# First tile's output projection split, and one modulation product placed earlier, in a two-layer trunk kernel

### What does this kernel compute?

```python
def token_mixers(h, ...):
    u = h @ w_in
    ya = conformer_conv(ua, ...)
    yb = hyena(ub, short_w, short_b, kf, hy_d)      # the long convolution, order 2
    yc = fourier_mix(uc)
    yd = attend(q, k, v)
    y = jnp.concatenate([ya, yb, yc, yd], axis=-1) @ w_out

def hyena(u, ...):
    ...
    for o, gate in enumerate((x1, x2)):
        zf = jnp.fft.rfft(z, n=2 * L, axis=1)
        y = jnp.fft.irfft(zf * kf[None, :, o, :], n=2 * L, axis=1)[:, :L]
        z = gate * (y + hy_d[o] * z)

def trunk_layer(x, mods, ...):
    sh1, sc1, g1, sh2, sc2, g2 = mods
    h = rmsnorm(x, n1) * (1 + sc1) + sh1
    y, k, v = token_mixers(h, ...)
    x = x + g1 * y
    h = rmsnorm(x, n2) * (1 + sc2) + sh2
    x = x + g2 * hier_moe(h, ...)
```

### What does the change do?

The first order now takes five modulation pieces (two before its inverse transform) and the second three; the loads follow. In the second order, ahead of the inverse transform, tile 0's first column half takes its products with chunks 0, 1, 4 and 5. After the last inverse transform come that half's chunks 6 and 7 and six chunks of the second half, and only then the wait for the long convolution; chunks 2 and 3 close both halves. Tile 0 uses PSUM banks 0 and 2 in place of 4 and 6, and a transposed modulation row moves from bank 2 to bank 7.

```diff
--- before.py
+++ after.py
@@ -697,11 +697,11 @@
                 sp.wait_ge(hy_u, nth(l, hy_u, 7))
                 spectra(l, 0)
                 out_unit(l, 3)
-                ada_piece(26 + 16 * l)
-                ada_piece(27 + 16 * l)
+                for p in range(26, 29):
+                    ada_piece(p + 16 * l)
                 sp.wait_ge(hy_y, nth(l, hy_y, 3))
                 spectra(l, 1)
-                for p in range(28, 32):
+                for p in range(29, 32):
                     ada_piece(p + 16 * l)
                 sp.wait_ge(hy_y, nth(l, hy_y, 6))
                 gate_rows(l, g1b)
@@ -993,7 +993,7 @@
                     pe.wait_ge(mods_ok, nth(l, mods_ok, (0, 4, 6)[b]))
                 for q in range(4):
                     if b == 0:
-                        last = tr(ps[:, (4, 2)[l], q * P:(q + 1) * P], adarow_l[l if b else 0][:, q * P:(q + 1) * P], ident)
+                        last = tr(ps[:, (4, 7)[l], q * P:(q + 1) * P], adarow_l[l if b else 0][:, q * P:(q + 1) * P], ident)
                     else:
                         r = 64 if b == 1 else 0
                         last = tr(ps[:, 5, 64 * q:64 * q + 64], adarow_l[l if b else 0][r:r + 64, q * P:(q + 1) * P], ident[r:r + 64, r:r + 64])
@@ -1312,6 +1312,17 @@
                     last.then_inc(at_pv, 1)
                     hyena_tile(i + 1, 4, KC)
 
+                wo = [wbuf(OUT_U + j, 2, D) for j in range(4)]
+
+                def out_products(t, h, chunks, first, last):
+
+                    bank = (0, 2)[h] if t == 0 else (4, 6)[h]
+                    for k in chunks:
+                        done = mm(ps[:, bank, :], yT[:, k, t * P:(t + 1) * P], wo[k // 2][:, k % 2, h * HALF:(h + 1) * HALF],
+                                  start=(first and k == chunks[0]), stop=(last and k == chunks[-1]))
+                    if last:
+                        done.then_inc(wo_mm, 1)
+
                 pe.wait_ge(yd_ok, nth(l, yd_ok, NT))
                 pe.wait_ge(hy_uc, nth(l, hy_uc, 6))
                 for o in range(2):
@@ -1322,7 +1333,7 @@
                             bank, col = (c, t * P) if t < 4 else (2 + c, 0)
                             last = tr(ps[:, bank, col:col + P], u[c][:, of_tile(t)], ident)
                         last.then_inc(hy_zt, 1)
-                    ada(24 + 16 * l + 4 * o)
+                    ada(24 + 16 * l + 5 * o)
                     pe.wait_ge(hy_z, nth(l, hy_z, 2 * (o + 1)))
 
                     for q in range(2):
@@ -1337,7 +1348,15 @@
                                               fwd_s[:, 2 * e + t, q * CH + f * P:q * CH + (f + 1) * P], zs[:, 2 * e + t, :],
                                               start=(t == 0), stop=(t == 1))
                             last.then_inc(hy_fz, 1)
-                    ada(25 + 16 * l + 4 * o)
+                    ada(25 + 16 * l + 5 * o)
+                    if o == 0:
+                        ada(26 + 16 * l)
+                    else:
+                        pe.wait_ge(hy_ez, nth(l, hy_ez, 4))
+                        pe.wait_ge(ya_ok, nth(l, ya_ok, 4))
+                        for j in (0, 2):
+                            pe.wait_ge(w_full[j], w_count(l, OUT_U + j))
+                        out_products(0, 0, (0, 1, 4, 5), True, False)
 
                     for c in range(2):
                         for e in range(2):
@@ -1351,13 +1370,14 @@
                             last = mm(ps[:, (4, 3)[c], 0:P], yspec[:, q, 4, c * P:(c + 1) * P], inv_p[:, q, :],
                                       start=(q == 0), stop=(q == 1))
                         last.then_inc(hy_inv, 1)
-                        ada(26 + 16 * l + 4 * o + c)
-
+                        if o == 0 or c == 0:
+                            ada(27 + 16 * l + 4 * o + c)
+
+                pe.wait_ge(w_full[3], w_count(l, OUT_U + 3))
+                out_products(0, 0, (6, 7), False, False)
+                out_products(0, 1, (0, 1, 4, 5, 6, 7), True, False)
                 pe.wait_ge(hy_zn, nth(l, hy_zn, 4))
-                pe.wait_ge(ya_ok, nth(l, ya_ok, 4))
-                for j in range(4):
-                    pe.wait_ge(w_full[j], w_count(l, OUT_U + j))
-                wo = [wbuf(OUT_U + j, 2, D) for j in range(4)]
+                pe.wait_ge(w_full[1], w_count(l, OUT_U + 1))
 
                 def router(t):
 
@@ -1397,13 +1417,9 @@
                 for t in range(NT):
                     for h in range(2):
                         n = 2 * t + h
-                        if n >= 2:
+                        if n >= 4:
                             pe.wait_ge(x_mid, nth(l, x_mid, 2 * (n - 2) + 1))
-                        for k in range(KC):
-                            last = mm(ps[:, (4, 6)[n % 2], :], yT[:, k, t * P:(t + 1) * P],
-                                      wo[k // 2][:, k % 2, h * HALF:(h + 1) * HALF], start=(k == 0), stop=(k == KC - 1))
-                            if k == KC - 1:
-                                last.then_inc(wo_mm, 1)
+                        out_products(t, h, range(KC) if t else (2, 3), t > 0, True)
                         if l and n == 0:
                             ada_columns(1, 2)
                         if h == 0 and t >= 1:
@@ -1936,7 +1952,7 @@
                     gate_row(l, b)
                 dve.wait_ge(ada_t, 3 * l + b + 2)
                 if b == 0:
-                    src = ps[:, (4, 2)[l], :].rearrange("p (q j r) -> p j q r", q=4, j=4)
+                    src = ps[:, (4, 7)[l], :].rearrange("p (q j r) -> p j q r", q=4, j=4)
                     for part in range(2):
                         add_bias(l, part, part, src[:, 2 * part:2 * part + 2, :, 0:2])
                 else:
@@ -2198,7 +2214,7 @@
                     g = 0 if t < 4 else 1
                     cols = slice(HALF * h, HALF * h + HALF)
                     dve.wait_ge(wo_mm, nth(l, wo_mm, n + 1))
-                    V.tensor_tensor(rtmp[:, h, :], ps[:, (4, 6)[n % 2], :], g1b[:, g, cols], ALU.mult).then_inc(x_mid, 1)
+                    V.tensor_tensor(rtmp[:, h, :], ps[:, (4, 6)[h] if t else (0, 2)[h], :], g1b[:, g, cols], ALU.mult).then_inc(x_mid, 1)
                     dve.wait_ge(x_mid, nth(l, x_mid, 2 * n + 1))
                     V.tensor_tensor(X[:, t, cols], X[:, t, cols], rtmp[:, h, :], ALU.add).then_inc(x_mid, 1)
```

### What does the profiler show before the change?

One profiled execution on the slowest core, in us unless ns is written; L12 is line 12 of the kernel. 1 busy time (PEld: TensorE's weight loads), 2 busy tenths in 40 slices (PEclk: granted clock), 3 DMA queues, 4 the chain that ended last, 5 costly groups with the idle time before them and its releaser, 6 DMA issues.

```text
span 1462.6 us, 17916 instructions
## 1 busy us (share of the span) xinstructions
PE 1258.9 (86%) x6924; PEld 743.8 (51%) x6924; DVE 696.6 (48%) x1544; ACT 330.7 (23%) x663; POOL 259.1 (18%) x265
## 2 busy tenths in 40 slices
PE   3899998978998879999887989898799988898770
PEld 1456474455455434656443866544555554454440
DVE  3326466456245455464333287553744534344335
ACT  4411125310233112111113311442013411111112
POOL 4210110000101223333330017100000022333220
PEclk9999999998999989999998999999899999999996
DMA  9757430144406999999998450203450489999985
GB/s 353 271 177 262 173 112 19 39 144 159 163 29 226 374 340 397 399 411 387 391 418 338 185 201 22 91 29 121 181 230 29 164 339 417 418 416 418 418 322 221
DMA packets 74679, 358.57 MB, mean 245 GB/s; under 512 B 13325, under 2 KB 22411, under 8 KB 39400
## 3 DMA queue, kind: packets, MB, share of 16 engines
q1 hardware_dynamic: 59164, 324.39, 57.1%
q0 software_dynamic: 12704, 22.03, 4.1%
q10 hardware_dynamic: 2732, 11.08, 1.9%
HBM read 340.36 MB, written 31.23 MB: 254 GB/s over the span
## 4 chain that ended last, share of the span: by engine, by line
PE 62%; DMA 15%; DVE 13%; issue 3%; ACT 3%; SPq 2%; POOL 1%; ACTq 0%; POOLq 0%; DVEq 0%
PE ps L1403 9%; PE ps L1462 7%; PE ps L1477 6%; DMA hT<-in_exp_up 5%; PE ps L1243 5%; DMA work<-h_scratch,tabs 4%; PE ps L1204 3%; PE ps L1113 2%; DMA ring<-in_ada_w 2%; PE ps L985 2%; PE ps L1336 2%; PE ps L1175 2%; PE ps L1150 2%; PE ps L1076 2%; PE ps L1038 1%
## 5 line engine op out<-in xcount | busy, mean ns | idle before, releaser
L1462 PE MATMUL ps<-ring,work 128*64 128x256 f32 x1312 | 151.0, 383 | 7.5 <-DMA ring<-in_exp_up 7.5
L1403 PE MATMUL ps<-ring,yT 128*128 128x512 f32 x320 | 141.0, 595 | 1.0 <-DVE yT L2193 1.0
L1462 PEld LDWEIGHTS ps<-ring,work 128*64 128x64 f32 x1312 | 97.1, 139 | 76.0 <-issue 32.7
L912 POOL DMA_INDIRECT y_scratch<-work,tabs x56 | 66.5, 1187 | 301.6 <-DVE work L2390 301.6
L907 POOL DMA_INDIRECT work<-h_scratch,tabs x60 | 62.2, 1037 | 284.3 <-DVE tabs L2284 259.4
L2070 DVE SCALAR_TENSOR_TENSOR work<-work,prmT 128x655 f32<-128x655 f32 x120 | 97.8, 893 | 0.0
L1403 PEld LDWEIGHTS ps<-ring,yT 128*128 128x128 f32 x320 | 59.5, 190 | 70.3 <-issue 68.4
L1243 PE MATMUL ps<-hT,ring 128*128 128x512 f32 x192 | 90.0, 612 | 1.1 <-DVE ring L2087 1.1
L1835 ACT ACTIVATE work<-ps 64x256 f32<-64x256 f32 x56 | 21.0, 375 | 286.1 <-PE ps L1462 286.0
L1462 PE MATMUL ps<-inv_s,work 128*64 128x256 f32 x304 | 68.9, 380 | 4.2 <-DMA mix_s<-in_exp_up 2.6
L1462 PE MATMUL ps<-mix_s,work 128*64 128x256 f32 x304 | 69.0, 380 | 0.0
(11 more groups left out here) (411 smaller groups left out, 2233.3 us busy)
## 6 DMA issues: line engine op xcount, KB each, us to landing
ring<-in_exp_gate SPq DMA_DIRECT2D x41, 1024.0 KB, 9.5
ring<-in_exp_up SPq DMA_DIRECT2D x41, 1024.0 KB, 13.1
ring<-in_ada_w SPq DMA_DIRECT2D x39, 1024.0 KB, 7.6
tables<-in_exp_down SPq DMA_DIRECT2D x25, 1024.0 KB, 12.6
ring<-in_exp_down SPq DMA_DIRECT2D x22, 1024.0 KB, 11.0
inv_s<-in_exp_gate SPq DMA_DIRECT2D x19, 1024.0 KB, 9.2
mix_s<-in_exp_up SPq DMA_DIRECT2D x19, 1024.0 KB, 12.9
ring<-in_w_in SPq DMA_DIRECT2D x16, 1024.0 KB, 9.6
```

Source lines behind the costliest of these rows:

```text
L912: pool.indirect_dma_start(Y_half, bass.IndirectOffsetOnAxis(ap=rows.bitcast(U32), axis=0), ye[:, s, :], None, bounds_check=2 * T * TOPK - ...
L1403: last = mm(ps[:, (4, 6)[n % 2], :], yT[:, k, t * P:(t + 1) * P], wo[k // 2][:, k % 2, h * HALF:(h + 1) * HALF], start=(k == 0), stop=(k = ...
L1462: last = mm(ps[BR * q:BR * q + BR, 1, 0:FE], xe[:, s, kb, BR * h:BR * h + BR], w[q][:, k, :], start=(k == 0), stop=(k == KC - 1))
```

### How fast was the old version?

| | before |
|---|---|
| median of 3 runs | 1463.74 us |
| all three runs | 1465.88, 1463.74, 1462.78 us |
| span of the profiled execution | 1462.6 us |
| TensorE matmul busy | 1258.9 us (86%) |
| VectorE busy | 696.6 us (48%) |
| ScalarE busy | 330.7 us (23%) |
| memory traffic | 358.57 MB, mean 245 GB/s |
| chain that ended last | PE 62%, DMA 15%, DVE 13% |

### What happened to the run time?

New time over old: 0.9923, so faster.

| | before | after |
|---|---|---|
| median | 1465.56 us (7 runs) | 1454.50 us (7 runs) |
| lowest, highest | 1460.60, 1472.45 us | 1448.29, 1463.86 us |
| ratio, 95% interval | | 0.9923 [0.9900, 0.9945] |
| the profiled execution | | 1463.86 us, span 1462.0 us |
| a second session with the same two kernels | 1465.67 us | 1454.27 us, ratio 0.9924 [0.9896, 0.9952] |

What follows compares the result with a forecast made beforehand. Around the change TensorE and VectorE were taken to hand each other the work; 3.6 + 1.07 + 0.97 = 5.6 us a layer, 11 us for both layers, all kept, gave 1453.0 us, range 1449.5 to 1457.5 us.

Steps and rivals of the forecast that it cites:

- Four products in the wait for VectorE, 3.6 us a layer: Second order: four projection products, 3.6 us, fit TensorE's 3.38 us idle and leave the stretch behind the inverse transform.
- The wait for the last gating covered, 0.97 us: Ahead of the projection: chunks 6 and 7 and the second half cover TensorE's 0.97 us wait in each layer.
- The modulation piece, 1.07 us: Behind the last inverse transform: the piece that left the second order saves 1.07 us a layer.
- The second half's transform can't start earlier, so a faster first transform earns nothing: Second order: first transform returns from 5.41 to 3.72 us, but a new wait of about 1.4 us takes it up.
- The added piece hides in the first order, and the second order starts as before: First order: the piece fills a wait for VectorE; the load ending the second order's 2.17 us wait is issued as before.
- The experts move with the shift: Expert phase, 418 GB/s at DMA share 1.02: its weight stream is released earlier, so the whole shift is kept.
- The way to slower, a lower clock in the experts: Shifted experts meet another lower-clock stretch; ten like 5.41 against 3.72 us cost 17 us, giving 1470 us; slower: chance 0.03.

### Why was the prediction right?

It gave 1453.0 us within 1449.5 to 1457.5; the median was 1454.5 us, 11 us or 0.77% under the kernel before. The 1.5 us between forecast and median lie in the starting point: the forecast set out from 1463.74 us, the median of three runs, where seven gave 1465.56. The main cause of the measured outcome is TensorE's idle time in the long convolution, above all in its second order, which work of the output projection now fills: from the start of the last inverse transform to tile 0's norm the kernel takes 21.61 and 21.76 us in the two layers where it took 27.22 and 27.41 us, together 11.3 us, the same within 0.01 us in both traces of the changed kernel and both of the one before. In layer 0 these 5.61 us are 3.43 for the four products in the wait for VectorE, 0.99 for the wait for the last gating and 1.19 for the modulation piece moved to the first order. Two steps of the argument held only in part: the moved piece was taken as a gain without a condition, and a transform at the lower clock was said to cost nothing. Neither did harm to the sum.

- **Four products in the wait for VectorE, 3.6 us a layer.** Measured: 3.43 us a layer. With these four products put back behind the last inverse transform, all else as changed, the stretches grew to 25.04 and 25.19 us, and the kernel was only 2.6 us (by the ratio of the runs; 4.0 us by the medians) faster than before instead of 11.
- **The wait for the last gating covered, 0.97 us.** Right: the wait is gone, and in the kernel with the products alone moved the two terms together made 4.42 and 4.47 us, against the 3.6 + 0.97 = 4.6 that the forecast had.
- **The modulation piece, 1.07 us.** Measured as 1.19 us a layer (22.80 against 21.61 us, 22.95 against 21.76 us), but only beside the moved products. With the piece alone moved the wait for the gating grew from 0.97 to 1.96 us, and the stretches stayed at 27.23 and 27.41 us. The term is worth something only where another one has already filled the wait behind it; the prediction added it without that condition, which the change as a whole happens to fulfil. The timed runs do not resolve it: with the products alone 1453.8 us, with both 1454.3.
- **The second half's transform can't start earlier, so a faster first transform earns nothing.** Mostly right: in both layers of both traces of the changed kernel the second half waited for VectorE, 1.73 us or so where about 1.4 was expected. It missed one case: the transform behind an empty gap took 3.72, 5.11 to 5.41 or 6.63 to 6.77 us. The longest ones reach past VectorE: the second half then starts 8.0 to 8.1 us after the first, as in five of the ten such stretches traced, against 6.9 us in the others and 6.8 us wherever the gap is filled. The filled gap saves those 1.1 us too, in some executions.
- **The added piece hides in the first order, and the second order starts as before.** Right in its result: the second order's first modulation piece began 29.9 to 31.1 us after the first order did, against 30.1 to 30.8 us in the kernel before. The piece's own load was late by 0.50 to 1.42 us, which had not been foreseen, and lay inside the wait for VectorE of 3.37 us.
- **The experts move with the shift.** Right: 317.4 us for layer 0's experts in the second trace of the change against 318.1 and 318.5 us before, and 285.6 and 285.9 against 285.4 and 285.2 in layer 1. So the experts' stream of weights took nothing back.
- **The way to slower, a lower clock in the experts.** It did occur, as one execution: in the first trace of the change layer 0's experts took 322.25 us with TensorE busy 285.0 us for what took 278.2 us in the other, and that execution came out at 1463.86 us. Nothing ties it to the change: the other six executions lie at 1448.3 to 1456.1 us.

What stays open is the piece alone: it measured 7.2 us slower (ratio 1.0049 [1.0026, 1.0072]) with both stretches unchanged. The unchanged kernel, loaded and timed again the same way, came out at 1.0015 [0.9996, 1.0034], and the piece alone with 1.25 us of products that nobody reads in its old place at 1.0002 [0.9983, 1.0021]. Whether the longer wait costs somewhere further on, or part of the 7 us is the spread from one loaded program to the next, these traces do not settle. The granted clock does not settle it either: its mean over the timed runs was 0.9595 with the piece alone moved against 0.9641 in the kernel before, but the unchanged kernel loaded again fell by as much, to 0.9608 against 0.9654. In the whole change the wait for the last gating does not exist.

The whole reading rests on comparing stages. By the span of one trace each, the kernel before (1462.6 us) and the changed one (1462.0 us) are equal.

### What carries over to other kernels?

An engine that waits inside a chain can take work from behind the chain, as far as that work's operands are complete: split an accumulation so that the chunks that are ready go into the gap and the late chunks close it. Terms of such a sum are not independent: work removed ahead of a wait is worth nothing until the wait itself is filled, so fill first and then count what the removal gives. Where two executions of one kernel differ by as much as the gain (the spans of its two traces lay 10 us apart here, before and after the change alike), cut the traces at the same instructions and compare the stages: the stretch that holds the change repeated to 0.01 us.

### What did the runs show of the hardware?

The granted clock behind the same idle is not the same each time. After a wait of 3.37 or 3.38 us the same 16 records of the inverse transform took 3.72 us (full clock), 5.11 to 5.41 us or 6.63 to 6.77 us, in different kernels and even in one execution: 3.72 us in layer 0 and 6.75 us in layer 1 of the repeated kernel before. The granted clock over these records was 1.00 in the first of these two and 0.53 in the second, and 0.67 where they took 5.41 us: after the same idle the clock stayed at 2.4 GHz or fell to 1.2 GHz, and came back sooner or later in the transform. What decides it these traces do not show. Where the gap was filled without a break, no transform in the second order ran long. The Trainium skill, in "TensorE: Matmul & The Clock Gate", the section on the clock gate, says that a monitor sets TensorE's clock by how busy the engine has been; the traces agree, with the added point that one and the same gap was followed by either level.

Breaking a wait up did not keep the clock up. In the first order of the changed kernel the added piece stands in the middle of the former wait of 3.37 us, and the transform behind it still took 5.17 us in layer 1, at a mean granted clock of 0.70, though no single idle stretch was longer than 1.45 us:

```profile
1029.53 1.07 PE L985 MATMUL ps<-ring,c_act 128*32 128x512 f32 x8 [0.85 <-DMA ring<-in_ada_w]
1032.04 5.17 PE L1367 MATMUL ps<-inv_s,hT 128*128 128x256 f32 x16 [1.45 <-DVE hT L2198]
```

One kernel's executions differ by several us in stretches with the same instructions: the front took 304.06 and 311.04 us in two traces of the kernel before, and layer 0's experts 317.37 and 322.25 us in two of the changed one.
